# Position transform of the Fourier heads: cosine and sine sums kept apart for positions 0 to n/2, outputs put together by sum and reversed difference

### What is the reference?

```python
def fourier_mix(u):
    """Real part of the orthonormal 2-D DFT over (positions, channels) per channel group."""
    b, l, w = u.shape
    uf = u.astype(jnp.float32).reshape(b, l, FOURIER_GROUPS, w // FOURIER_GROUPS)
    y = jnp.fft.fft2(uf, axes=(1, 3), norm="ortho").real
    return y.reshape(b, l, w).astype(u.dtype)
...
    y_four = fourier_mix(u_four)
    y_conv = short_conv(b_gate, c_gate, u_conv, conv_w, conv_b)
    y = jnp.concatenate([y_gla, y_four, y_conv], axis=-1) @ w_out
```

### What was edited?

The tables of cosine and sine are even and odd in the output position, so only positions 0 to n/2 are computed. TensorE no longer adds the sine part onto the cosine part: the two go to separate halves of A0 and A1 (cosine sums at column 0, sine sums at column 512), n/2 + 2 columns wide. The number of matmuls stays 72 in layer 0 and 48 in layer 1. ScalarE copies the sine sums to a new place `fy`, VectorE writes the positions above n/2 as the difference in reversed order and then those up to n/2 as the sum, frees A0 or A1, and tells ScalarE, which writes `h_hi` from `fy`; GpSimd now makes `h_lo`, which VectorE did before. `wout` waits for GpSimd's two subtractions (`four_lo`). The stream chunks keep their size.

```diff
+import itertools
 from contextlib import ExitStack
 
 import numpy as np
@@ -440,6 +441,7 @@
                 cgz = sb("cgz", [P, 2, TOK], stack=early)
                 bg = sb("bg", [P, 2, TOK], stack=early)
             uF = vst
+            fy = ktok[:, :, :].rearrange("p (c a) b -> p c (a b)", c=2)
             cv = zs[:, :, :].rearrange("p a b -> p (a b)")[:, 0:TOK]
             with late:
                 E = sb("E", [P, 2, 2, 3, 2, P], stack=late)
@@ -470,7 +472,7 @@
         csil_zero, csil_ready = sem("csil_zero"), sem("csil_ready")
         lr_ones = sem("lr_ones")
         zneg_ready, zln_ready, ku_ready = sem("zneg_ready"), sem("zln_ready"), sem("ku_ready")
-        ab_hi, four_hi = sem("ab_hi"), sem("four_hi")
+        ab_hi, four_s, four_f, four_hi, four_lo = sem("ab_hi"), sem("four_s"), sem("four_f"), sem("four_hi"), sem("four_lo")
         conv_f, conv_hi, conv_ready = sem("conv_f"), sem("conv_hi"), sem("conv_ready")
         qk_ready = sem("qk_ready")
         osq_ready, orstd_ready, yg_ready, yhi_ready, ylo_ready = (
@@ -592,6 +594,13 @@
                     k, (t0, t1, _) = e[4], span(e)
                     pool.wait_ge(rstd_ready, RSTD[("mean",) + e[1:4]])
                     pool.tensor_tensor(y[:, k, t0:t1], y[:, k, t0:t1], rstd[:, t0:t1], ALU.mult).then_inc(yn_ready, 1)
+                if e[0] == "dft" and e[2] == (3 if e[1] else 4):
+                    low_until(PLAN.n0[e] + RING)
+                    for ch in range(2):
+                        T = tokens(e[1])
+                        pool.wait_ge(four_hi, 2 * e[1] + ch + 1)
+                        pool.tensor_tensor(h_lo[:, 4 + ch, 0:T], fy[:, ch, 0:T], h_hi[:, 4 + ch, 0:T].bitcast(F32),
+                                           ALU.subtract).then_inc(four_lo, 1)
                 if e[0] == "nrm" and e[4] not in LOW_V:
                     low_until(PLAN.n0[e] + (RAW if PLAN.n0[e] == 0 else RING - 1))
                     k, (t0, t1, _) = e[4], span(e)
@@ -736,15 +745,16 @@
                     ab = [t[:, 0:4, :].rearrange("p a b -> p (a b)") for t in H]
                     ctx_part = e[2] == 4
                     tts = (4, 5) if ctx_part else (e[2],)
-                    w = CTX if ctx_part else SEQ
+                    w = CTX // 2 + 2 if ctx_part else SEQ // 2 + 2
                     for ch in range(2):
-                        dst = A[ch][:, SEQ:TOK] if ctx_part else A[ch][:, 0:SEQ]
                         for a, tt in enumerate(tts):
                             for part in range(2):
+                                at = 512 * part + (SEQ // 2 + 2 if ctx_part else 0)
+                                dst = A[ch][:, at:at + w]
                                 lhs = [t[:, tt * 512 + ch * 256 + part * P:tt * 512 + ch * 256 + (part + 1) * P] for t in ab]
                                 o = (2 * a + part) * w
-                                first = part == 0 and (a == 0 if ctx_part else e[2] == 0)
-                                last = part == 1 and (a == 1 if ctx_part else e[2] == 3)
+                                first = a == 0 if ctx_part else e[2] == 0
+                                last = a == 1 if ctx_part else e[2] == 3
                                 for p, (l, r) in enumerate(((lhs[0], w_hi), (lhs[0], w_lo), (lhs[1], w_hi))):
                                     m = pe.matmul(dst, l, r[:, s, o:o + w], start=(first and p == 0), stop=(last and p == 2))
                     m.then_inc(chunk_used, 1)
@@ -793,7 +803,7 @@
                                       start=True, stop=True)
                     m.then_inc(full["msq"], 1)
                 elif kind == "wout":
-                    read_out(pe, ("dft", L, 0))
+                    pe.wait_ge(four_lo, 2 * (L + 1))
                     pe.wait_ge(conv_ready, 2 * (L + 1))
 
                     def ready(k):
@@ -968,7 +978,12 @@
                     if end:
                         act.wait_ge(chunk_used, n0 + 1)
                         for ch in range(2):
-                            act.activation(h_hi[:, 4 + ch, 0:tokens(L)], A[ch][:, 0:tokens(L)], ACT.Copy).then_inc(four_hi, 1)
+                            for t0, n, at in ((0, SEQ, 0), (SEQ, CTX, SEQ // 2 + 2))[:1 if L else 2]:
+                                m = act.activation(fy[:, ch, t0:t0 + n // 2 + 1], A[ch][:, 512 + at:512 + at + n // 2 + 1], ACT.Copy)
+                            m.then_inc(four_s, 1)
+                        for ch in range(2):
+                            act.wait_ge(four_f, 2 * L + ch + 1)
+                            act.activation(h_hi[:, 4 + ch, 0:tokens(L)], fy[:, ch, 0:tokens(L)], ACT.Copy).then_inc(four_hi, 1)
                         high(n0 + RING)
                 elif kind == "gate":
                     tt, g = e[2], e[3]
@@ -1204,10 +1219,18 @@
                                               ALU.subtract).then_inc(conv_ready, 1)
                     if e[2] == (3 if L else 4):
                         for ch in range(2):
-                            dve.wait_ge(four_hi, 2 * L + ch + 1)
-                            m = dve.tensor_tensor(h_lo[:, 4 + ch, 0:T], A[ch][:, 0:T], h_hi[:, 4 + ch, 0:T].bitcast(F32),
-                                                  ALU.subtract)
+                            dve.wait_ge(four_s, 2 * L + ch + 1)
+                            spans = ((0, SEQ, 0), (SEQ, CTX, SEQ // 2 + 2))[:1 if L else 2]
+                            for t0, n, at in spans:
+                                m = dve.tensor_tensor(fy[:, ch, t0 + n - 1:t0 + n // 2:-1], A[ch][:, at + 1:at + n // 2],
+                                                      fy[:, ch, t0 + 1:t0 + n // 2], ALU.subtract)
+                            link(m)
+                            for t0, n, at in spans:
+                                s = fy[:, ch, t0:t0 + n // 2 + 1]
+                                m = dve.tensor_tensor(s, A[ch][:, at:at + n // 2 + 1], s, ALU.add)
                             m.then_inc(free[f"A{ch}"], 1)
+                            dve.wait_ge(free[f"A{ch}"], PLAN.before[("dft", L, 0)][ch][1] + 1)
+                            dve.sem_inc(four_f, 1)
                 elif kind == "gate":
                     tt, g = e[2], e[3]
                     b = turn(L, tt)
@@ -1340,12 +1363,10 @@
         for i, c in enumerate(chunks_of(e)):
             dst = out[PLAN.n0[e] + i]
             if c[0] == "dft":
-                if c[1] < 4:
-                    dst[:, 0:512], dst[:, 512:] = (t[c[1] * P:(c[1] + 1) * P] for t in dft[SEQ])
-                else:
-                    for s in range(2):
-                        for q in range(2):
-                            dst[:, (2 * s + q) * CTX:(2 * s + q + 1) * CTX] = dft[CTX][q][s * P:(s + 1) * P]
+                n, tts = (SEQ, (c[1],)) if c[1] < 4 else (CTX, (0, 1))
+                h = n // 2 + 2
+                for i, (s, q) in enumerate(itertools.product(tts, range(2))):
+                    dst[:, i * h:(i + 1) * h] = dft[n][q][s * P:(s + 1) * P, 0:h]
                 continue
             name = {"in": "w_in", "out": "w_out", "fin": "w_ffn_in", "fout": "w_ffn_out"}[c[0]]
             w = a[name][c[1]]
```

### Where does the old version spend its time?

One profiled execution on the slowest core, in us unless ns is written; L12 is line 12 of the kernel. 1 busy time (PEld: TensorE's weight loads), 2 busy tenths in 40 slices (PEclk: granted clock), 3 DMA queues, 4 the chain that ended last, 5 costly groups with the idle time before them and its releaser, 6 DMA issues.

```text
span 1789.4 us, 22456 instructions
## 1 busy us (share of the span) xinstructions
PE 1684.3 (94%) x9084; PEld 1353.3 (76%) x9084; DVE 665.7 (37%) x847; ACT 516.7 (29%) x752; POOL 572.5 (32%) x259
## 2 busy tenths in 40 slices
PE   5799999999899999999999988999998899999995
PEld 1577877877578888888888856778786588888884
DVE  1510236558832111111112696115647521122136
ACT  3533213422432211221122245242322422222220
POOL 0522222115332222232232443233304444444433
PEclk9899999999999999999999999999989999999998
DMA  8434342124521122122112374342213133333221
GB/s 329 167 117 143 118 142 96 46 94 153 188 67 63 59 62 69 59 59 71 59 59 70 94 259 143 118 141 72 82 49 105 47 97 96 100 95 94 94 97 67
DMA packets 47867, 185.18 MB, mean 103 GB/s; under 512 B 4854, under 2 KB 8822, under 8 KB 41144
## 3 DMA queue, kind: packets, MB, share of 16 engines
q1 hardware_dynamic: 40816, 168.48, 28.2%
q10 hardware_dynamic: 6984, 15.75, 2.4%
HBM read 175.83 MB, written 8.39 MB: 103 GB/s over the span
## 4 chain that ended last, share of the span: by engine, by line
PE 72%; issue 12%; DVE 9%; POOL 3%; ACT 3%; DMA 1%; ACTq 0%; DVEq 0%; POOLq 0%
PE A L617 61%; POOL w_lo L572 2%; PE A L785 2%; DVE x L1309 2%; DVE y L1316 2%; PE A L781 1%; DVE y L1308 1%; PE N L849 1%; DVE h_lo L1321 1%; DMA posc<-pos_col 1%; PE G L756 1%; DVE sqb L1283 1%; PE N L769 1%; PE A L792 1%; PE A L749 1%
## 5 line engine op out<-in xcount | busy, mean ns | idle before, releaser
L572 POOL TENSOR_TENSOR w_lo<-raw,w_hi 128x1024 fp32r<-128x1024 f32 (+1 forms) x219 | 525.0, 2398 | 1111.6 <-ACT w_hi L873 1111.6
L617 PE MATMUL A<-h_hi,w_hi 128*128 128x512 f32 (+1 forms) x1808 | 570.2, 363 | 33.7 <-DVE h_lo L1321 22.5
L617 PE MATMUL A<-h_lo,w_hi 128*128 128x512 f32 (+1 forms) x1808 | 558.6, 356 | 0.0
L617 PE MATMUL A<-h_hi,w_lo 128*128 128x512 f32 (+1 forms) x1808 | 557.6, 356 | 0.0
L873 ACT ACTIVATE w_hi<-raw 128x1024 fp32r<-128x1024 f32 (+1 forms) x219 | 228.1, 1042 | 811.8 <-PE A L617 773.4
L617 PEld LDWEIGHTS A<-h_hi,w_hi 128*128 128x128 f32 x1808 | 306.2, 190 | 111.5 <-issue 19.8
L617 PEld LDWEIGHTS A<-h_lo,w_hi 128*128 128x128 f32 x1808 | 307.9, 191 | 49.4 <-issue 0.2
L617 PEld LDWEIGHTS A<-h_hi,w_lo 128*128 128x128 f32 x1808 | 306.4, 190 | 51.3
L1293 DVE TENSOR_TENSOR sqb<-sqb,A 128x768 f32<-128x768 f32 (+1 forms) x44 | 36.1, 821 | 427.0 <-PE A L617 426.7
L617 PE MATMUL A<-g_hi,w_hi 128*128 128x512 f32 (+1 forms) x528 | 169.5, 360 | 0.5 <-DVE g_lo L1296 0.4
L617 PE MATMUL A<-g_lo,w_hi 128*128 128x512 f32 (+1 forms) x528 | 168.0, 357 | 0.0
(11 more groups left out here) (131 smaller groups left out, 1219.9 us busy)
## 6 DMA issues: line engine op xcount, KB each, us to landing
raw<-stream SPq DMA_DIRECT2D x219, 512.0 KB, 3.5
mraw<-modw SPq DMA_DIRECT2D x42, 1024.0 KB, 4.9
raw<-modw SPq DMA_DIRECT2D x6, 1024.0 KB, 15.0
x<-x_keep ACTq DMA_DIRECT2D x4, 1536.0 KB, 8.0
x_keep<-x ACTq DMA_DIRECT2D x4, 1024.0 KB, 7.2
x<-xT SPq DMA_DIRECT2D x1, 2048.0 KB, 9.5
x_keep<-x ACTq DMA_DIRECT2D x4, 512.0 KB, 6.2
out_dram<-x ACTq DMA_DIRECT2D x4, 512.0 KB, 2.8
```

Of the source, the lines that this page charges most:

```text
L572: pool.tensor_tensor(w_lo[:, n % RING, 0:WIDTH[n]], raw[:, n % RAW, 0:WIDTH[n]], w_hi[:, n % RING, 0:WIDTH[n]].bitcast(F32), ALU.subtract) ...
L617: m = pe.matmul(dst[:, t0:t1], a, b[:, k, t0:t1], start=(first and p == 0), stop=(last and p == 2))
```

### How long did it take before?

| | before |
|---|---|
| median of 3 runs | 1793.74 us (1792.3 to 1801.79) |
| profiled execution, its time / its span | 1791.2 / 1789.4 us |
| granted TensorE clock, mean | 0.977 |
| TensorE matmul busy | 1684.3 us (94%) |
| VectorE busy | 665.7 us (37%) |
| ScalarE busy | 516.7 us (29%) |
| GpSimd busy | 572.5 us (32%) |
| `dft` matmuls (L749) | 120, from 301.6 to 315.8 us (layer 0) and 1273.0 to 1284.3 us (layer 1) |

### What was expected?

TensorE was taken to bound the position transform, with the first `o` behind it waiting for VectorE's Pm. About 0.9 us won in each layer gave 1793.7 - 1.8, rounded to 1792 us, range 1786 to 1799.

### What happened to the run time?

The edit cost 0.77% of the run time.

The changed kernel took 1810.37 us (median of 7 runs, 1807.12 to 1811.11), the kernel before 1793.74 us beside it (1792.1 to 1802.07); the ratio, taken over all executions and not from the two medians, is 1.0077, 95% interval 1.0056 to 1.0099. The change made the kernel slower, by 0.8%. One thing is needed to read all later numbers: of 51 executions of the kernel before 22 lay between 1791.3 and 1796.9 us and 29 between 1800.4 and 1804.7 us (mean granted clock about 0.973 and 0.968), for a reason that no trace here shows, so its median in one comparison can be 1794 and in another 1801.

The account below looks back on a forecast made before the run.

Parts of the forecast that it names:

- TensorE's saving does not reach the end: Behind the position transform: of 11.7 us TensorE work saved over both layers, about 0.9 us per layer is won.
- The `h_hi` and `h_lo` splits cost nothing: Both splits fall into the attention stretch, where `wout` is some 60 us away, and add no time.
- Columns are cost, also at 130: Position transform: cost goes by columns; the context's 24 matmuls per layer, at 130 columns, save perhaps 0.05 us each, 1.3 us.
- the idle time taken as harmless in the likeliest case: TensorE's new idle of 4 to 7 us per layer, behind the transform, adds no term to the 1792 us sum.
- the strongest way to the slower side: TensorE's new idle lets the granted clock fall, about 7 us once per layer, 1806 us; slower by over 0.5%: 0.09.

### Why was the prediction wrong?

Forecast was 1792 us, no change, with a chance of 0.09 for slower by over 0.5%; measured was 1810.37 us beside 1793.74, outside the range of 1786 to 1799.

- **Main cause of the measured outcome.** TensorE's work in the position transform got 5.5 and 5.2 us shorter, but the first attention product behind it (`o`) waits for Pm, the masked scores that VectorE writes, and these came hardly earlier. TensorE stood idle 6.61 us in layer 0 and 5.16 us in layer 1, in place of 1.42 and about 0.5. In this idle time its granted clock fell to half, and the attention behind it ran at 1.2 GHz for about 17 us in each layer: the first 66 matmul records took 15.0 us in place of 8.2, twice 6.8 us lost, and 1.8 us more in the rest of the two stretches. Two runs show it from both sides. In the kernel without the change, three more writes of VectorE ahead of Pm stretched the idle time at that place to 8.2 and 7.3 us, and besides its own length this cost the same 6.8 us per layer over those records (1824.4 us). In the changed kernel, thrown-away matmuls that filled the gap brought 1810.4 down to 1791.3 us. The new hand-over isn't the main cause: with the transform's matmuls narrowed alone and the old hand-over kept, TensorE stood idle 5.7 and 4.6 us, the first 66 records took the same 15.0 us, and the kernel took 1807.4 us.
- **TensorE's saving does not reach the end, because the hand-over of the PSUM tensor A0 and of Pm holds `o` back: right, and more so than forecast.** The first `o` came 18.3 us after the transform's start against 18.6 before in layer 0, and 14.2 against 14.8 in layer 1: 0.3 and 0.5 us won, where 0.9 each was forecast. In layer 0 ScalarE's copies of the transform's sums did start earlier, 13.2 us after the transform's start in place of 14.4, near the 1.3 us that the forecast had worked out through ScalarE, GpSimd and the DMA. But from there to Pm took 3.43 us in place of 2.57, where the forecast had allowed for 0.4 us more. With ScalarE's waits for the weight stream moved out of the way, the first `o` of layer 0 came 14.0 us after the transform's start in place of 18.3.
- **The `h_hi` and `h_lo` splits cost nothing: right.** No wait of TensorE in the changed kernel ends on GpSimd's two new subtractions.
- **Columns are cost, also at 130: wrong, and without effect.** 258-column matmuls start 0.12 us apart, 130-column ones 0.11, where a saving of 0.05 us on 0.11 was assumed; so the transform of layer 0 got 5.5 us shorter and not 6.5. What 130 columns wait for is probably the weight load: its records follow one another 0.11 us apart as well, and cover 8.85 of 9.00 us in the changed transform. By the Trainium skill, page "TensorE: Matmul & The Clock Gate", section "LDWEIGHTS (loading the stationary operand)", a load takes the number of weight columns over 1.2 ns, which gives an estimate of 107 ns for 128 columns; the trace agrees with 0.11 us. TensorE had to wait for Pm in any case, so this can have changed little in the total.
- **The step that failed: the idle time taken as harmless in the likeliest case.** The sum held no term for the clock, and the runs showed 7.9 us in layer 0 and 7.6 in layer 1. The prediction had named this very mechanism as the strongest way to the slower side, priced it at 7 us at a time, once per layer, 1806 us, and put it within the 0.09. So the price was nearly right and the chance was wrong. With the gap filled the kernel took 1791.3 us, near the 1792 of a sum without that term. Two stretches of the trace before bear on the chance. From 285 to 301 us, ahead of layer 0's transform, TensorE was idle for 3.2 of 16 us in short gaps and the clock stood at 1.00, as it did behind the 1.42 us ahead of `o`. But at the end of layer 1's attention the clock averaged 0.57 over 16 us, and the last gap ahead of that fall was 0.71 us long. If that can be enough in this stretch, 5 us could hardly be expected to pass without a fall. The two rows, from the kernel before:

```profile
285.00:301.00 16.00, 12.84 (x76) 9.67 (x75) 9.50 (x19) 5.34 (x8) 2.35 (x1) 1.00 0.12 40
```

```profile
1317.72 0.68 PE L781 MATMUL A<-Pm,vtok 128*128 128x128 f32 x4 [0.71 <-issue]
```

The Trainium skill, page "TensorE: Matmul & The Clock Gate", section "HAM oscillation — how this bites in real kernels", says of a kernel whose groups of matmuls each wait several microseconds for a DMA that the array falls back to half rate in the wait, so that each group starts slow. The trace agrees for both layers: behind 6.6 and 5.2 us of idle time `o` starts at a clock of 0.50.

### What carries over to other kernels?

Work taken off the engine that sets the pace, just ahead of a point where it waits for another engine, turns into idle time; on TensorE this idle time can have a price of its own, here 7.6 and 7.9 us behind gaps of 5.2 and 6.6 us, with mostly small matmuls behind them. Before such a change, look for what ends the next wait, move that first, and read the granted clock behind the gaps that the kernel already has. If the clock is lost, matmuls whose result is thrown away are a cheap test, and here they gave back all of it.

### What did the runs show of the hardware?

- In this attention stretch the length of the gap ahead of `o` decided mainly whether the clock fell before `o` started or behind its start. In the profiled executions, with 8.2, 7.3, 6.6, 5.7, 5.2 and 4.6 us of idle time the clock fell within the gap, 2.6 to 4.8 us into it; with 3.6, 2.3 and 2.1 us it fell 0.9, 2.5 and 3.1 us behind the start of `o`; with 1.7 and 1.4 us it held; with 1.1 us it held once and fell once, 2.4 us behind the start of `o`; with 0.5 us and less it held. Counted from the start of the gap, the ten falls came 2.6 to 5.2 us on, so a longer gap didn't bring the fall later or clearly sooner. One profile per kernel stands behind each, so this is an order, not a threshold.
- The clock also falls and stays low while TensorE counts as busy. In the changed kernel with all but 1.1 us of the gap filled it fell to 0.72 and 0.50 in windows with 4.00 of 4.00 us busy, and in the changed kernel it stayed at 0.50 for 17.1 us with 17.05 us busy. Most matmuls there are 64 and 128 columns wide, with full float32 operands. Which of these matters was not tried.
